# Shift terms of a joint norm summed on VectorE, squares through PSUM, and one wide matmul of ones

### What does this kernel compute?

```python
def rms_norm(x, g):
    y = x * lax.rsqrt(jnp.mean(x * x, axis=-1, keepdims=True) + EPS)
    return y * g
def modulate(x, m, i):
    return x * (1 + m[:, 3 * i + 1][:, None]) + m[:, 3 * i][:, None]
def ffn_sublayer(x, m, i, g, w_in, w_out):
    u = modulate(rms_norm(x, g), m, i)
    return x + 0.5 * m[:, 3 * i + 2][:, None] * swiglu(u, w_in, w_out)

m_lat, m_ctx = adaln_mod(c, w_mod[l], b_mod[l]), adaln_mod(c_ctx, w_mod[l], b_mod[l])[None]
x_lat = ffn_sublayer(x_lat, m_lat, 0, norm_g[l, 0], ffn_w_in[l, 0], ffn_w_out[l, 0])   # norm n0
u_lat = modulate(rms_norm(x_lat, norm_g[l, 1]), m_lat, 1)                              # norm n1
...  # q, k, v, Fourier, attention, w_o, added to x_lat
x_lat = ffn_sublayer(x_lat, m_lat, 2, norm_g[l, 2], ffn_w_in[l, 1], ffn_w_out[l, 1])   # norm n2
```

### What was edited?

The shift terms of a late block are products of the raw weights and the shift on VectorE, added over partitions by the same transposes and reduction that serve the modulation. ScalarE squares each finished tile into a bank and VectorE adds the bank to the sum. ScalarE writes the early product twice, to a bank and rounded to u_hi, and VectorE subtracts one from the other. At five norms (all joint norms but n0_0) one matmul by a 128x128 tile of ones puts each token's sum into all partitions, and root and reciprocal are taken on the full width; the narrow sums and the spreading transposes go. At n0_0 the context half is normed within down1, and one late block is left instead of two. Some modulation pairs move to other GEMMs.

```diff
-    gemm("down1", down(a["w_ffn_down"][0]), 16, per=4, kt=DOWN_KT, cols=P, banks=(0, 1), mod=1, acc=2)
+    gemm("down1", down(a["w_ffn_down"][0]), 16, per=4, kt=DOWN_KT, cols=P, banks=(0, 1), mod=1,
+         mod_bodies=range(3), acc=2, shift=("n0_0", 1))
+    plan.add("ctx_norm", diag=1, bc=1, xn=KD, u=KD)
     norm("n_ffn_post", TO_X, summed=True)
...
+            def rows_gemm(name, rows, halves, nxt=None, beside=None):
+
+                st = gemms[name]
+                tiles = st.acc
+
+                def tile(i, t, final):
+                    n = i * tiles + t
+                    at = bass.ds(n, 1)
+                    w = S * len(halves)
+                    src = rows[:, at, span(halves)] if rows is x else rows[:, at, :]
+                    act.wait_ge(taken[t], st.taken(i, t))
+                    if final and t == tiles - 1 and not st.whole:
+                        act.activation(xn[:, 1:2, 0:w], src, ACT.Square).then_inc(square_done, 1)
+                    else:
+                        act.wait_ge(acc_step, n + (st.acc0 + 1))
+                        act.activation(bank[4][:, 0:w].rearrange("p (o t) -> p o t", o=1), src, ACT.Square).then_inc(square_done, 1)
+                    if nxt is None:
+                        return
+                    act.wait_ge(early_lo, n + (plan.at(nxt, "early") + 1))
+                    early_tile(nxt, at, bank[5])
+
+                def body(i, final):
+                    for c in range(st.per):
+                        if final and beside is not None:
+                            beside(c)
+                        for t in range(2):
+                            done = 2 * c + t if st.per == 2 else c // 2
+                            due = st.per == 2 or (c % 2 == 1 and t == 1)
+                            last = final and c == st.per - 1 and t == 1
+                            if last:
+                                tile(i, done, final)
+                            split_two_ahead(st, i, c, final, [t])
+                            if due and not last:
+                                tile(i, done, final)
+
+                if st.bodies == 2:
+                    body(0, False)
+                else:
+                    with act.Fori(0, st.bodies - 1) as i:
...
+                if name in WIDE:
+                    act.wait_ge(early_lo, plan.at(name, "early") + KD + 1)
+                    act.activation(bank[5][:, 0:w], bank[4][:, 0:w], ACT.Sqrt, bias=eps[:, 0:1], scale=1.0 / D).then_inc(taken[4], 1)
+                    return
...
+            def early_tile(name, at, product):
+
+                i, halves = int(name[1]), late_halves(name)
+                for dst in (product, u_hi):
+                    for n, h in enumerate(halves):
+                        cols = slice(h * S, (h + 1) * S)
+                        out = u_hi[:, at, cols] if dst is u_hi else product[:, n * S:(n + 1) * S].rearrange("p (o t) -> p o t", o=1)
+                        ins = act.activation(out, x[:, at, cols], ACT.Identity, scale=mod_a[:, i, at, h])
                 ins.then_inc(early_hi, 1)
...
+            def rstd_of(name, w, beside=None):
 
                 nt = w // P
                 dve.wait_ge(taken[4], plan.at(name, "b4") + 1)
-                if name == "n0_0":
-                    dve.wait_ge(ctx_ready, 1)
+                if name in WIDE:
+                    dve.reciprocal(bank[5][:, 0:w], bank[5][:, 0:w]).then_inc(diag_ready, 1)
+                    beside()
+                    dve.wait_ge(diag_ready, plan.at(name, "diag") + 1)
+                    return
                 dve.reciprocal(rms[:, 1, 0:nt], rms[:, 0, 0:nt]).then_inc(diag_ready, 1)
+                if beside is not None:
+                    beside()
...
+            def early_rest(name, at, n, product):
+
+                halves = late_halves(name)
+                dve.wait_ge(early_hi, n + (plan.at(name, "early") + 1))
+                dve.tensor_tensor(u_lo[:, at, span(halves)], product[:, 0:S * len(halves)].rearrange("p (o t) -> p o t", o=1),
+                                  u_hi[:, at, span(halves)].bitcast(f32), ALU.subtract).then_inc(early_lo, 1)
...
-                    dve.wait_ge(shift_done, plan.at(name, "shift") + st.n_late)
-                    tiles = bank[2][:, 0:8 * st.n_late].rearrange("p (t c) -> p t c", c=4)
-                    n_tiles = 2 * st.n_late
-                    dve.tensor_copy(shift[:, 0:n_tiles, :], tiles[:, :, 0:2]).then_inc(dve_step, 1)
-                    steps[0] += 1
-                    dve.wait_ge(dve_step, steps[0])
-                    dve.tensor_tensor(shift[:, 0:n_tiles, :], tiles[:, :, 2:4], shift[:, 0:n_tiles, :], ALU.add) \
-                       .then_inc(taken[2], 1)
-                    dve.wait_ge(taken[2], plan.at(name, "b2") + 1)
+                    dve.wait_ge(mod_done, turn + 2)
+                    dve.tensor_reduce(shift[:, :, :].rearrange("p t h -> p (t h)"), bank[7][:, :].rearrange("p (c n) -> p c n", c=4),
+                                      AX.X, ALU.add).then_inc(taken[7], 1)
+                    dve.wait_ge(taken[7], turn + 2)
...
-            def sum_squares(st, i, t, src, w, final):
-
-                n = i * (2 * st.acc) + (st.acc0 + 2 * t)
-                dve.tensor_tensor(xn[:, t % 2:t % 2 + 1, 0:w], src, src, ALU.mult).then_inc(acc_step, 1)
+                dve.wait_ge(scaled, sc0 + 2)
+
+            def sum_squares(st, i, t, w, final):
+
                 if final and t == st.acc - 1 and not st.whole:
                     return
-                dve.wait_ge(acc_step, n + 1)
+                n = i * st.acc + t
+                dve.wait_ge(acc_step, n + (st.acc0 + 1))
+                dve.wait_ge(square_done, n + (st.square0 + 1))
                 acc = root[:, 0, 0:w]
-                dve.tensor_tensor(acc, acc, xn[:, t % 2, 0:w], ALU.add).then_inc(acc_step, 1)
-                dve.wait_ge(acc_step, n + 2)
+                dve.tensor_tensor(acc, acc, bank[4][:, 0:w], ALU.add).then_inc(acc_step, 1)
 
             def clear_sums():
...
+            def shift_products(name, first=0, last=KD):
+
+                old = before_joint(name)
+                n = old.first + old.blocks
+                dve.wait_ge(raw_ready[n % 2], 16 * (n // 2 + 1))
+                block = raw[n % 2][:, :].rearrange("p (k n) -> p k n", n=BLK)
+                products(old.shift_turn, old.shift_step, late_halves(name), lambda k: block[:, k, :],
+                         lambda k, h: mod[:, 3 * int(name[1]) * KD + k, h:h + 1], first, last)
...
+            def rows_gemm(name, tile, beside=None):
+
+                st = gemms[name]
+
+                def body(i, final):
+                    pairs = st.pairs(i)
+                    if final and beside is not None:
+                        beside()
+                    for t in range(st.acc):
+                        turns = pairs[t:t + 1] if st.per == 4 else []
+                        for pair, turn, step in turns:
+                            mod_products(pair, turn, step)
+                        if final and st.whole and t == (0 if st.per == 2 else 1):
+                            shift_products(st.shift)
+                        tile(st, i, t, final)
+                        for pair, turn, step in turns:
+                            take_mod(st, pair, turn)
+
+                if st.bodies == 2:
...
+            def residual(i_mod, halves, per, nxt=None):
+
+                def tile(st, i, t, final):
+                    dve.wait_ge(group_done, st.done(i, per(t)))
+                    at = bass.ds(i * st.acc + t, 1)
+                    for h in halves:
+                        lo = (h - halves[0]) * S
+                        cols = x[:, at, h * S:(h + 1) * S]
+                        ins = dve.scalar_tensor_tensor(cols, bank[t][:, lo:lo + S].rearrange("p (o t) -> p o t", o=1),
+                                                       mod_g[:, i_mod, at, h], cols, ALU.mult, ALU.add)
+                    ins.then_inc(taken[t], 1)
+                    sum_squares(st, i, t, S * len(halves), final)
+                    if nxt is not None:
+                        early_rest(nxt, at, i * st.acc + t, bank[5])
+                return tile
+
...
+            rows_gemm("down1", copy_y(4), context_rows)
+            shift_products("n0_0", 0, 4)
+            norm_x("n_ffn_post", "g_ffn_post", beside=lambda: shift_products("n0_0", 4, KD),
+                   then=lambda k: early_rest("n0_0", bass.ds(k, 1), k, bank[3]))
...
+            def modulate(turn, steps, halves=(CTX, LAT)):
+
+                pe.wait_ge(taken[7], turn + 1)
+                pe.wait_ge(mod_step, steps)
                 for c in range(2):
-                    for h in range(2):
+                    for h in halves:
                         ins = pe.transpose(bank[7][:, (2 * c + h) * P:(2 * c + h + 1) * P],
                                            mod_acc[:, h, c * P:(c + 1) * P], ident)
                 ins.then_inc(mod_done, 1)
 
```

(160 more changed lines are left out.)

411 lines of the change are left out of this document (144 added, 267 removed).

### What does the profiler show before the change?

One profiled execution on the slowest core, in us unless ns is written; L12 is line 12 of the kernel. 1 busy time (PEld: TensorE's weight loads), 2 busy tenths in 40 slices (PEclk: granted clock), 3 DMA queues, 4 the chain that ended last, 5 costly groups with the idle time before them and its releaser, 6 DMA issues.

```text
span 2760.1 us, 43204 instructions
## 1 busy us (share of the span) xinstructions
PE 2654.1 (96%) x15300; PEld 2290.9 (83%) x15300; DVE 1462.8 (53%) x3162; ACT 1013.6 (37%) x1812; POOL 1313.6 (48%) x654
## 2 busy tenths in 40 slices
PE   7998989989999999999999999999999999998997
PEld 7968989977888888867778888888888888888997
DVE  3562765657446653455486555675445442647222
ACT  4444457433222232256524222232222242463432
POOL 4505758744443444233344444444444453455875
PEclk9999989989999999999999999999999999999999
DMA  5604735654444543121233443544443442324554
GB/s 191 222 24 154 228 122 183 177 158 130 144 137 130 154 158 122 39 69 62 77 107 107 138 149 120 163 145 142 148 132 115 130 156 84 100 92 138 168 168 121
DMA packets 414002, 365.80 MB, mean 133 GB/s; under 512 B 7484, under 2 KB 412558, under 8 KB 413888
## 3 DMA queue, kind: packets, MB, share of 16 engines
q1 hardware_dynamic: 411448, 359.14, 41.3%
q10 hardware_dynamic: 2440, 5.16, 0.5%
HBM read 363.19 MB, written 1.08 MB: 132 GB/s over the span
## 4 chain that ended last, share of the span: by engine, by line
PE 68%; issue 14%; POOL 13%; DVE 3%; ACT 2%; POOLq 0%; DMA 0%; SPq 0%; ACTq 0%; DVEq 0%
PE bank L1881 55%; POOL w_lo L716 13%; PE bank L2370 2%; PE bank L1952 1%; PE bank L2410 1%; PE bank L1890 1%; PE bank L1953 1%; PE bank L1957 1%; PE bank L2094 1%; PE bank L2049 1%; PE bank L2315 1%; PE bank L2095 1%; PE bank L2099 1%; DVE stat L1787 1%; PE bank L2074 1%
## 5 line engine op out<-in xcount | busy, mean ns | idle before, releaser
L716 POOL TENSOR_TENSOR w_lo<-raw,w_hi 128x1024 fp32r<-128x1024 f32 (+2 forms) x602 | 1287.0, 2151 | 1344.3 <-ACT w_hi L787 810.7
L1881 PE MATMUL bank<-u_hi,w_hi 128*128 128x512 f32 (+1 forms) x2376 | 814.3, 343 | 7.6 <-POOL w_lo L716 3.1
L1881 PE MATMUL bank<-u_hi,w_lo 128*128 128x512 f32 (+1 forms) x2376 | 806.4, 339 | 0.0
L1881 PE MATMUL bank<-u_lo,w_hi 128*128 128x512 f32 (+1 forms) x2376 | 805.8, 339 | 0.0
L787 ACT ACTIVATE w_hi<-raw 128x1024 fp32r<-128x1024 f32 (+3 forms) x388 | 362.1, 948 | 947.9 <-PE bank L1881 753.2
L1881 PEld LDWEIGHTS bank<-u_hi,w_hi 128*128 128x128 f32 x2376 | 453.0, 191 | 77.3 <-issue 28.6
L1881 PEld LDWEIGHTS bank<-u_hi,w_lo 128*128 128x128 f32 x2376 | 452.8, 191 | 49.1
L1881 PEld LDWEIGHTS bank<-u_lo,w_hi 128*128 128x128 f32 x2376 | 453.1, 191 | 46.6
L1415 DVE SCALAR_TENSOR_TENSOR bank<-mod_raw,cond,bank 128x256 f32<-128x256 f32 x864 | 344.9, 483 | 0.0
L1881 PE MATMUL bank<-hid_hi,w_hi 128*128 128x512 f32 (+1 forms) x880 | 311.2, 354 | 16.4 <-POOL w_lo L716 16.1
L1881 PE MATMUL bank<-hid_lo,w_hi 128*128 128x512 f32 (+1 forms) x880 | 307.2, 349 | 0.0
(11 more groups left out here) (266 smaller groups left out, 3766.8 us busy)
## 6 DMA issues: line engine op xcount, KB each, us to landing
raw<-in_ffn_w_in SPq DMA_DIRECT2D x88, 1024.0 KB, 5.1
mod_raw<-in_w_mod SPq DMA_DIRECT2D x144, 512.0 KB, 4.0
raw<-in_w_in SPq DMA_DIRECT2D x67, 1024.0 KB, 5.2
raw<-in_ffn_w_out SPq DMA_DIRECT2D x64, 704.0 KB, 4.7
raw<-in_w_ffn_up SPq DMA_DIRECT2D x22, 1024.0 KB, 5.0
raw<-in_w_ffn_down SPq DMA_DIRECT2D x16, 704.0 KB, 4.7
raw<-in_w_attn_out SPq DMA_DIRECT2D x8, 1024.0 KB, 5.0
raw<-in_w_o SPq DMA_DIRECT2D x8, 1024.0 KB, 5.0
```

Of the source, the lines that this page charges most:

```text
L716: pool.tensor_tensor(st.half(t, w_lo[slot]), st.half(t, raw[slot]), st.half(t, w_hi[slot]).bitcast(f32), ALU.subtract).then_inc(lo_ready, 1)
L1881: ins = pe.matmul(dst, s, v, start=first and n == 0, stop=final and n == 2)
```

### What were the times without the change?

| what | value |
|---|---|
| time, median of 3 runs | 2760.98 us (2753.1 to 2762.22) |
| the profiled execution | 2761.91 us, span 2760.1 us |
| TensorE matmuls, busy | 2654.1 us (96%) |
| VectorE, busy | 1462.8 us (53%) |
| ScalarE, busy | 1013.6 us (37%) |
| GpSimd, busy | 1313.6 us (48%) |
| mean granted clock of TensorE | 0.978 |

### What was expected?

TensorE, busy 96% of the span, was taken to set the pace. From 2761 us: 32 off for shift matmuls, 4 back for transposes, 9 off for waits and clock, 12 given back, making 2736 us, range 2715 to 2754.

### Faster or slower?

Change in run time: -0.47%.

The kernel after takes 2745.75 us (median of 6 runs, 2742.51 to 2749.28) against 2758.98 us of the kernel before beside it: a ratio of 0.9953, 95% interval [0.9938, 0.9968], or 13.2 us less. 2736 us was forecast.

A forecast was written before the change was run, and what follows sets the result against it.

The forecast's parts named there:

- the cause that was named: Over the span: TensorE sets the pace, and taking the 224 shift matmuls off its path saves 32 us.
- TensorE sets the pace, as it is busy 96% of the span: Whole span: work leaves the end only as far as it leaves TensorE's path or shortens what TensorE waits for.
- the forecast's own argument for the other side: At norms: shift matmuls only filled waiting time, new gaps halve the clock; 28 us becomes waits, 2773 us; slower: chance 0.09.
- Shift matmuls: 32 us off, 4 us back for transposes: At norms: 224 shift matmuls leave TensorE, 32 us; a few 128-wide transposes per norm replace them, about 4 us.
- Squares on ScalarE: 9 us back: Ends of w_out and last w_o: VectorE catches up, shortening TensorE's 8.1 and 5.6 us waits; 9 us back with clock.
- the 1.7 and 1.0 us of the forecast: VectorE's square and sum per 512-wide tile, said to make it late at the ends of w_out and last w_o.
- The wide matmul and the reciprocal: even, and 1 us per norm: Five norms: wide matmul of ones replaces four narrow ones and transposes, even; later full-bank reciprocal shares about 1 us each.
- The first joint norm: 7 us given back: At n0_0: root, spread and first normed tile open about 4 us; context rows and down1's end 3 more.
- the longer chain of early tiles: Five norms: longer ScalarE-VectorE chain per early tile, with the later full-bank reciprocal, gives back about 1 us each.

### Why was the prediction right, and where its terms were wrong?

The forecast was 2736 us, faster, with a range of 2715 to 2754 us; the measured 2745.75 us lies in it, with 13.2 us of gain where 25 were expected. The direction rests on the cause that was named; the sum is off by half and agrees less well term by term.

**The main cause.** The gain comes from taking the four-column shift matmuls off TensorE, at a point where VectorE's end of the GEMM had been shortened as well. Putting 160 of them back into the kernel after, at five norms, made it 20.7 us slower, more than the whole gain. The kernel after nets only 13.2 us because two side effects of the change give time back. One line moved the modulation transposes of down1, the first block's last GEMM, to an earlier place: with them back in the old place the kernel took 2733.61 us, 12.7 us less. The other is a reciprocal over a full bank: narrowed to four columns it let the kernel take 2735.16 us, 11.2 us less. The two were not undone together.

**TensorE sets the pace, as it is busy 96% of the span.** Wrong around the norms. There the matmuls filled time in which VectorE finished the last tiles. In the kernel before, leaving out 196 of the 224, which take 28 us, gave 10.7 us, and TensorE's waits for the sum of squares rose from 9.5 to 23.4 us. This was the forecast's own argument for the other side, and it held in the old kernel though not in the new one: with VectorE's squares and sums cut to four columns as well, the same cut gave 26.1 us.

**Shift matmuls: 32 us off, 4 us back for transposes.** They were priced by their own time alone. In the kernel after, 160 of them, at 3.5 us for the 32 of a norm, cost 20.7 us. Around the first layer's third norm TensorE's granted clock averaged 1.00 over 20 us without them and 0.83 with them put back, though TensorE was busy all 20 us then: it fell to its lower level, 1.2 GHz, while they ran, and the 512-wide matmuls behind them started 0.43 us apart, not 0.23. The kernel before shows 0.83 there too, but still shows 0.83 with only four of the 32 matmuls left, as TensorE then stood idle 4.8 us at this norm. So the clock is shown to be a cost of theirs in the new kernel, not in the old one. The Trainium skill, in "TensorE: Matmul & The Clock Gate", section "Part 1: The HAM clock gate", has the clock gate set by how busy TensorE has been; in the run with them put back the records show it busy all the while and the clock lower, so a busy share in the records does not tell which clock comes next. The transposes came out near their price: 18 more of them, and 4.8 us more of TensorE.

**Squares on ScalarE: 9 us back.** Part of the effect was there: the 8.1 us wait at the end of w_out, the GEMM that ends the first block's attention, went to 0.6 us, and VectorE ended 4.0 us behind the first layer's w_o, not 7.5. The reason given was wrong in part. With the old square put back on VectorE as extra work, 76 us of it in all, the kernel lost 0.9 us, and the wait at the end of w_out was 1.2 us. Moving the square is not what counts in the new kernel. What counts at w_out is mainly the add, which now reads a bank; only the last square differs there besides. At the joint norms the low part reads a bank too, and the sum is asked for one tile later; which of these counts more was not separated.

A bank matters here because of GpSimd. Squares read and written in SBUF had taken 0.42 to 2.39 us each, adds from a bank never over 0.69 us. Cut to four columns, the same squares and adds in SBUF took 0.16 us while GpSimd rested and up to 2.3 us while it ran, ending with its instruction. So the 1.7 and 1.0 us of the forecast were not the work of a square and an add, but an average with this wait in it. The Trainium skill, "SBUF — State Buffer", section "SBUF: two separate sides", says that a VectorE operation with two SBUF inputs and a GpSimd operation that reads SBUF lock each other out for a whole instruction; these times agree.

**The wide matmul and the reciprocal: even, and 1 us per norm.** The wide matmuls of ones took 5.2 us at the five norms. The narrow sums of squares and the spreading transposes fell from 18.1 to 6.3 us of TensorE over the span, so this term was some 6 us better than even, a part of it because they had run at the lower clock. The reciprocal was mis-sized: 3.37 us for 512 columns and 1.77 us for 256, against 0.19 us for 4, and 11.2 us of the 15.2 us in all reached the end. It stands ahead of a chain in which VectorE does not rest, and TensorE's next block is paced by that chain at 1.70 us a tile in place of 1.37, much of it in gaps that no list of waits shows. The Trainium skill, "VectorE: DVE Perf Modes", section "First, the fixed hardware budget", has the reciprocal as an iterated divide with a repeat count of 8; the trace has (3.37 - 1.77) / 256 = 6.2 ns a column, against (0.69 - 0.42) / 256 = 1.05 ns for the add, about six times.

**The first joint norm: 7 us given back.** TensorE's idle pieces from the last down1 matmul to the second block of the next GEMM are 3.3, 2.1, 3.2, 0.6 and 1.3 us after, 10.5 us in all, where the kernel before had 1.6 us. The forecast had 4 us of them behind the late block and 3 at the end of down1; 1.9 us stand behind it. The other 8.6 us stand ahead of it, for ScalarE's last square, for a reciprocal and for the first early tile. From that norm's first late matmul to the next norm's the kernel still took 9.3 us less (387.3 to 378.0), with one late block fewer and no shift matmuls in it.

**What had no term at all.** In down1 TensorE asks for the modulation sums after the second of four blocks, half a body before their weights have landed and been multiplied. It stood 8.5, 7.7 and 7.8 us, and a body grew from 19.0 to 26.6 us. Put back, a body takes 21.3 us, of which 2.9 us is a new wait for GpSimd's weight parts; what leads to it was not tried.

That the total still came within 10 us is in part luck. The early transposes (12.7 us) and the reciprocal (11.2 us, where 5 stood for it and the longer chain of early tiles) are 19 us of loss beyond the sum, if they add. Some 9 us must then have come back elsewhere, the wide matmul among them; the runs do not say where.

### What carries over to other kernels?

A matmul that fills another engine's tail is worth little by itself: shorten that tail first or together with it, and price both as one change. Before shortening an operation of VectorE between tiles in SBUF, look at whether its time is work or a wait for GpSimd: fewer columns do not help against the wait, an operand in a bank does. When a small vector operation is widened to a full bank to save transposes, look at what the widened form costs and whether it heads a chain without rest. When work is shared out anew over a loop, check for each loop that the new place of a wait still lies behind the landing of its data.

### What did the hardware show that was not expected?

- Four-column matmuls keep TensorE busy in the records and can still leave it at the lower clock: with 32 of them put back into the kernel after, 0.83 over 20 us in which TensorE was busy throughout, against 1.00 without them. In the kernel before, leaving out 28 of the 32 did not raise the 0.83, as a wait of 4.75 us stood there instead.
- A square or an add of VectorE on four columns in SBUF takes 0.16 us alone and up to 2.3 us beside GpSimd's subtraction for w_lo, whose end it then waits for; the add of 512 columns with one operand in a bank takes 0.69 us throughout.
- VectorE's reciprocal takes 6.2 ns a column on a bank, six times an add, and 0.19 us in all for four columns.
- A slow-down of TensorE can sit largely in the pitch of its matmuls: 11.2 us went with the narrow reciprocal, while the listed waits for normed tiles fell by 4.6 us.
